# Even layer: the two mixers are placed between the units of the in-projection, and the out-projection begins with its attention half

## Time and profile before

| | us |
|---|---|
| median of 3 runs | 611.22 (611.0 to 614.2) |
| the profiled execution, its own time | 608.84 |
| span of its trace | 607.1 |
| PE busy over the span | 551.1 (91%) |
| DVE busy | 338.2 (56%) |
| ACT busy | 248.4 (41%) |
| POOL busy | 79.8 (13%) |

### The profile page before, as it was taken

One profiled execution on the slowest core, in us unless ns is written; L12 is line 12 of the kernel. 1 busy time (PEld: TensorE's weight loads), 2 busy tenths in 40 slices (PEclk: granted clock), 3 DMA queues, 4 the chain that ended last, 5 costly groups with the idle time before them and its releaser, 6 DMA issues.

```text
span 607.1 us, 12163 instructions
## 1 busy us (share of the span) xinstructions
PE 551.1 (91%) x5178; PEld 454.1 (75%) x5178; DVE 338.2 (56%) x601; ACT 248.4 (41%) x470; POOL 79.8 (13%) x99
## 2 busy tenths in 40 slices
PE   6999987679989999978999999999989879999975
PEld 6999976679666654635998999899879766754631
DVE  3557659964543344337799655556646563344335
ACT  5556364435323332315654633443434433332311
POOL 6600253310100000002100380000110100000000
PEclk9999998879788999989999989999999989999989
DMA  9995300016979999999756342000013999999993
GB/s 326 269 369 182 119 2 1 0 70 235 406 274 412 408 362 412 409 409 362 250 188 207 91 158 70 1 3 4 1 70 112 397 366 399 408 401 411 409 408 123
DMA packets 55672, 144.23 MB, mean 238 GB/s; under 512 B 4276, under 2 KB 29072, under 8 KB 55488
## 3 DMA queue, kind: packets, MB, share of 16 engines
q1 hardware_dynamic: 54496, 141.88, 61.9%
q0 software_dynamic: 944, 1.48, 1.2%
q10 hardware_dynamic: 176, 0.07, 0.1%
HBM read 142.36 MB, written 1.05 MB: 236 GB/s over the span
## 4 chain that ended last, share of the span: by engine, by line
PE 78%; DVE 12%; ACT 5%; issue 3%; POOL 1%; DMA 1%; ACTq 0%; DVEq 0%
PE PS L1900 11%; PE PS L1861 7%; PE PS L530 7%; PE PS L532 7%; PE PS L531 6%; PE PS L1922 5%; PE PS L1936 4%; PE PS L566 3%; PE PS L568 3%; PE PS L567 3%; PE PS L1937 2%; PE PS L2199 2%; DVE WL L526 2%; PE PS L2220 2%; DVE SL L1146 2%
## 5 line engine op out<-in xcount | busy, mean ns | idle before, releaser
L526 DVE TENSOR_TENSOR WL<-RAW,WH 128x768 fp32r<-128x768 f32 (+2 forms) x96 | 84.7, 920 | 43.4 <-ACT WH L520 43.0
L530 PE MATMUL PS<-WH,HTH 128*128 128x384 f32 (+2 forms) x272 | 90.4, 332 | 3.1 <-DVE HTL L1138 1.4
L532 PE MATMUL PS<-WH,HTL 128*128 128x384 f32 (+2 forms) x272 | 89.1, 328 | 0.0
L531 PE MATMUL PS<-WL,HTH 128*128 128x384 f32 (+2 forms) x272 | 88.9, 327 | 0.0
L1138 DVE TENSOR_TENSOR X<-PS,X 128x512 f32<-128x512 f32 (+2 forms) x84 | 53.9, 664 | 52.2 <-PE PS L1937 36.1
L520 ACT ACTIVATE WH<-RAW 128x768 fp32r<-128x768 f32 (+2 forms) x96 | 71.2, 791 | 12.8 <-PE PS L532 10.1
L530 PEld LDWEIGHTS PS<-WH,HTH 128*128 128x128 f32 x272 | 52.0, 191 | 4.7 <-DVE HTL L1138 2.2
L531 PEld LDWEIGHTS PS<-WL,HTH 128*128 128x128 f32 x272 | 52.0, 191 | 0.0
L532 PEld LDWEIGHTS PS<-WH,HTL 128*128 128x128 f32 x272 | 51.8, 190 | 0.0
L901 ACT ACTIVATE SIL<-PS,MW 128x128 f32<-128x128 f32 x18 | 6.6, 367 | 110.4 <-PE PS L1900 100.8
L566 PE MATMUL PS<-HTH,WH 128*128 128x256 f32 x160 | 45.7, 286 | 0.2 <-DVE HTL L1146 0.2
(11 more groups left out here) (355 smaller groups left out, 1086.2 us busy)
## 6 DMA issues: line engine op xcount, KB each, us to landing
RAW<-moe_w_gate SPq DMA_DIRECT2D x32, 512.0 KB, 7.8
RAW<-moe_w_up SPq DMA_DIRECT2D x32, 512.0 KB, 8.4
RAW<-moe_w_down SPq DMA_DIRECT2D x32, 512.0 KB, 13.1
XG<-moe_w_gate SPq DMA_DIRECT2D x32, 512.0 KB, 8.9
XG<-moe_w_up SPq DMA_DIRECT2D x32, 512.0 KB, 10.0
XD<-moe_w_down SPq DMA_DIRECT2D x32, 512.0 KB, 14.0
RAW<-od_w_in SPq DMA_DIRECT2D x9, 1536.0 KB, 7.2
RAW<-ev_w_in SPq DMA_DIRECT2D x5, 1536.0 KB, 15.5
```

Of the source, the lines that this page charges most:

```text
L526: done(nc.vector.tensor_tensor(out=lo, in0=raw, in1=hi.bitcast(F32), op=ALU.subtract), "unit_lo")
L530: nc.tensor.matmul(ps, ah, bh, start=start, stop=False)
L531: nc.tensor.matmul(ps, ah, bl, start=False, stop=False)
L532: return nc.tensor.matmul(ps, al, bh, start=False, stop=stop)
```

```diff
...
-OUT_UNITS = ([(c, j) for c in range(3) for j in range(4)],
+OUT_UNITS = ([(c, j) for c in range(3) for j in (0, 1)] + [(c, j) for c in range(3) for j in (2, 3)],
...
+        def slot_at(i):
+
+            return i % SLOTS if i < slot_of[0, "out", 0] else (i + 1) % SLOTS
...
+            if layer == 0 and what == "in" and c >= 5:
+                return ((0, 1), (2, 3))[(c - 5) % 2][n]
...
+        A_PIECES = [(0, 0, 0), (1, 1, 1)]
+        B_PIECES = [(2, 2, 6), (3, 3, 7)]
...
-            done(nc.scalar.activation(hi, raw, ACT.Copy), "unit_hi")
+            done(nc.scalar.activation(hi, raw, ACT.Copy, scale=BCOLG if scaled(i, j) else 1.0), "unit_hi")
...
+            def softmax_exp(i):
+
+                act.wait_ge(sem("a_mx"), i + 1)
+                b = (4, 2)[i]
+                for n in range(8):
+                    c = 8 * i + n
+                    nc.scalar.activation(SB[:, i, n, :], PS[:, b + n // 4, (n % 4) * P:(n % 4 + 1) * P], ACT.Exp,
+                                         scale=ARQ[:, c:c + 1], bias=ANB[:, c:c + 1], accum_out=ADEN[:, c:c + 1])
+                done(nc.scalar.activation(ASM[:, 8 * i:8 * i + 8], ASM[:, 8 * i:8 * i + 8], ACT.Exp), "a_P")
...
+            split(3, 0, 1)
+            bounds_exp()
+            split(3, 2)
+            evacuate(0, 2)
+            split(3, 3)
+            split(4, 0, 1)
+            log_forget()
+            split(4, 2, 3)
+            act.wait_ge(sem("mask"), 3)
+            evacuate(0, 3)
+            split(5, 0, 1)
             b_exp(2)
+            split(5, 2, 3)
             b_exp(3)
-            for i in range(NT):
-                act.wait_ge(sem("a_D"), i + 1)
-                done(nc.scalar.activation(SB[:, i, :, :], SB[:, i, :, :], ACT.Exp), "a_P")
-            done(nc.scalar.activation(ASM, ASM, ACT.Exp), "a_P")
+            split(6, 0)
+            evacuate(0, 4)
+            qk_squares()
+            q_rows(0)
+            split(6, 1)
+            q_rows(1)
             b_exp(4)
-            for n in range(4):
-                act.wait_ge(sem("a_PT"), n + 1)
-                done(nc.scalar.activation(PTS[:, n // 2, 4 * (n % 2):4 * (n % 2) + 4, :],
-                                          PS[:, n, :].rearrange("p (h t) -> p h t", h=4), ACT.Copy), "a_PTS")
-            for L in range(5, 9):
-                b_exp(L)
-            act.wait_ge(sem("b_cp"), 7)
-            act.wait_ge(sem("b_mm"), 8)
-            done(nc.scalar.activation(AT[0:64, :, :, CH:].rearrange("p i h t -> p (i h) t"),
-                                      PS[0:64, 6, :].rearrange("p (n t) -> p n t", n=8), ACT.Copy), "b_off")
-            act.wait_ge(sem("b_mm"), 9)
-            done(nc.scalar.activation(AXB[:, :, :], PS[:, 4, :].rearrange("p (h t) -> p h t", h=4), ACT.Copy), "b_off")
-            act.wait_ge(sem("a_mix"), 2)
-            for n in range(OUT_AHEAD):
-                out_split(0, n)
-            for i in range(NT):
-                act.wait_ge(sem("b_O"), i + 1)
-                done(nc.scalar.activation(SQB[:, i, :, :], PS[:, 6 + i, :].rearrange("p (h n) -> p h n", h=4), ACT.Square), "b_sq")
-            lhs_hi(1)
-            act.wait_ge(sem("mix"), 2)
-            for n in range(OUT_AHEAD, 12):
-                out_split(0, n)
+            split(6, 2, 3)
+            k_rows()
+            b_exp(5)
+            evacuate(0, 5)
+            split(7, 0, 1)
+            swapped_values()
+            split(7, 2)
+            softmax_exp(0)
+            b_exp(6)
+            split(7, 3)
+            b_exp(7)
+            evacuate(0, 6)
+            out_splits(0, 1)
+            probs_T(0)
+            out_splits(2)
+            softmax_exp(1)
+            out_splits(3)
+            b_exp(8)
+            own_state()
+            evacuate(0, n0)
+            probs_T(1)
+            first_state()
+            out_splits(4)
+            lhs_hi(1, A_PIECES)
+            squares(0)
+            squares(1)
+            output_gate()
+            out_splits(5, 6, 7)
+            lhs_hi(1, B_PIECES)
+            out_splits(8, 9, 10, 11)
...
+            def first_factors():
+
+                dve.wait_ge(sem("b_rst"), 1)
+                m1 = odd(ML[:, 1, :])
+                for h in range(4):
+                    link(ts(m1[:, P * h:P * (h + 1), :], odd(TF[:, h, :]), LBC[:, h:h + 1], MUL, LBO[:, h:h + 1], ADD))
+                done(tt(m1, m1, odd(TQ[:, :, :].rearrange("p h t -> p (h t)")), MUL), "b_ml")
...
+            def softmax_max(i):
+
+                dve.wait_ge(sem("a_S"), i + 1)
+                b = (4, 2)[i]
+                c8 = slice(8 * i, 8 * i + 8)
+                mx, mx4 = AMX[:, c8], AMX[:, c8].rearrange("p (b a) -> p b a", b=2)
+                link(total(mx, PS[:, b:b + 2, :].rearrange("p a (h k) -> p (a h) k", k=P), ALU.max))
+                link(tt(mx, mx, ARQ[:, c8], MUL))
+                link(tt(mx4, mx4, sk, ALU.max))
+                link(tt(ASM[:, c8].rearrange("p (b a) -> p b a", b=2), sk, mx4, SUB))
+                done(ts(ANB[:, c8], mx, -1.0, MUL), "a_mx")
+
+            def softmax_norm(i):
+                dve.wait_ge(sem("a_P"), i + 1)
+                c8 = slice(8 * i, 8 * i + 8)
+                link(tt(ADEN[:, c8], ADEN[:, c8], ASM[:, c8], ADD))
+                link(nc.vector.reciprocal(ADEN[:, c8], ADEN[:, c8]))
+                done(tt(SB[:, i, :, :], SB[:, i, :, :], bc(ADEN[:, c8], 2, [P, 8, P]), MUL), "a_D")
...
-                done(nc.vector.copy_predicated(at8, bc(mask(L - 1), 1, [P, 8, P]),
-                                               PS[:, b:b + 2, :].rearrange("p i (h t) -> p (i h) t", h=4)), "b_cp")
+                c = 2 ** L
+                sh = [P, 8, P // c, c // 2]
+                m1 = mask(L - 1).rearrange("p (m c) -> p m c", c=c)[:, :, c // 2:]
+                done(nc.vector.copy_predicated(at8.rearrange("p n (m c) -> p n m c", c=c)[:, :, :, c // 2:],
+                                               m1.unsqueeze(1).to_broadcast(sh),
+                                               PS[:, 6 + L % 2, :].rearrange("p (n m c) -> p n m c", n=8, c=c // 2)), "b_cp")
...
+            split(3, 0, 1)
+            bounds()
+            split(3, 2, 3)
+            keys_and_queries()
+            split(4, 0, 1)
+            first_factors()
+            scan()
+            diagonal()
+            split(4, 2, 3)
+            b_factors(2)
+            split(5, 0, 1)
+            b_factors(3)
+            split(5, 2)
+            b_place(1)
+            qk_sums()
+            split(5, 3)
+            split(6, 0)
+            b_place(2)
+            b_factors(4)
+            normed_keys()
+            split(6, 1)
+            b_factors(5)
+            split(6, 2, 3)
+            softmax_max(0)
+            split(7, 0)
+            b_place(3)
+            split(7, 1)
+            b_place(4)
+            softmax_norm(0)
+            split(7, 2)
+            b_factors(6)
+            split(7, 3)
+            softmax_max(1)
+            b_place(5)
+            b_factors(7)
+            out_splits(0)
+            b_place(6)
+            softmax_norm(1)
+            b_factors(8)
+            out_splits(1, 2, 3, 4)
+            lhs_lo(1, A_PIECES)
+            head_sums(0)
+            head_sums(1)
+            gated_rows(0)
+            gated_rows(1)
+            out_splits(5, 6, 7)
+            lhs_lo(1, B_PIECES)
+            out_splits(8, 9)
+            out_add(0, 0)
+            out_splits(10, 11)
+            out_add(0, 1)
...
+            def units(c, *js):
+                for j in js:
+                    if j == 0:
+                        pe.wait_ge(sem("proj_ev"), bank_free(0, "in", c, NT))
+                    project_unit(pe, 0, "in", c, j)
...
+                m, c = ML[:, L % 2, :], 2 ** L
                 for i in range(NT):
                     for h in range(4):
                         fr = m[:, h * T + i * P:h * T + (i + 1) * P]
-                        last = mm(PS[:, b + i, h * P:(h + 1) * P], fr, fr, start=True, stop=True)
+                        n = 4 * i + h
+                        last = mm(PS[:, 6 + L % 2, CH * n:CH * (n + 1)].rearrange("p (m c) -> p m c", c=c // 2),
+                                  KH[:, h, i * P:(i + 1) * P] if L == 1 else fr,
+                                  fr.rearrange("p (m c) -> p m c", c=c)[:, :, c // 2:], start=True, stop=True)
...
+            def attention_T():
+
+                pe.wait_ge(sem("a_PTS"), 2)
+                pe.wait_ge(sem("a_vs"), 2)
+                pe.wait_ge(sem("proj_ev"), proj_total[0])
+                for g in range(2):
+                    out4 = PS[:, g, :].rearrange("p (a t) -> p a t", a=2)
+                    for i in range(NT):
+                        for half in range(2):
+                            v = VS if (i, half) == (1, 0) else TA[:, i, 640:768]
+                            ts = slice((2 * i + half) * CH, (2 * i + half + 1) * CH)
+                            for par in range(2):
+                                n = 4 * par + 2 * g
```

(219 more changed lines are left out.)

324 lines of the change are left out of this document (100 added, 224 removed).

## The result

The kernel after takes 591.37 us (median of 5 runs, 590.52 to 591.6) against 611.22 us before (611.0 to 614.2), a ratio of 0.966 (0.963 to 0.968): 19.9 us less. The span of the profiled execution is 589.3 us, before it was 607.1 us: 17.8 us less, as the profiled execution of before (608.84 us) was 2.4 us quicker than its median.

The account below looks back on a forecast made before the run. The prediction took TensorE to bound the two stages laid together. At most some 24 us could go, less 5 us for waits in the fixed lists, leaving about 19 us: 592 us, between 584 and 602 us 8 times in 10.

Parts of the forecast that it names:

- TensorE bounds the two stages laid together: In-projection and mixers together: TensorE sets the time, its mixer work falling from 39 us to about 28 us.
- At most 24 us can go at the seam: Between in-projection and out-projection, 52.6 us: at most some 24 us go, less 5 us for fixed-list waits, leaving about 19.
- The gain reaches the end: After the out-projection: the about 19 us saved should reach the kernel's end, since the expert layer's loads move with it.
- The wait from the first state's product to the out-projection: Before the out-projection: the 12.4 us wait (116.7 to 129.1) is covered by six attention units of 2.1 us.
- The six placements of the levels into the decay matrix: VectorE's mixer work: six placements of 1.31 us should halve, saving 4 us.
- Splits stuck behind mixer waits starve TensorE: In the twenty units: TensorE starves 3 us each, 60 us against 52.6 gained, ending about 618 us; slower given 0.04.

## Why the prediction was right, and where a step of it was not

The main cause of the measured gain of 19.9 us is that TensorE no longer stands still around the even layer's mixers, and two orders of work bring that about: the mixers' pieces between the units of the in-projection, and the attention half of the out-projection first. With the mixers put back behind the in-projection the kernel took 599.6 us in place of 591.4, with the out-projection kept waiting for the recurrence's half 600.0 us, and with both undone 610.4 us, ratio 1.000 (0.997 to 1.003) to the kernel before. By the traces the out-projection ended 22.8 us earlier than before, and 13.7 us of that go when both orders are undone.

- *TensorE bounds the two stages laid together: its waits go, and its mixer work shrinks from 39 to about 28 us.* Right. Between 36 us and the router its waits on other engines fell from 15.1 us to 3.8 us, and from 75 to 120 us it was busy for 44.7 of 45 us, against 33.4 before. The clock rose with it, from 0.89 and 0.90 to 1.00, as forecast. The stretch from the first product of chunk 3 of the in-projection, behind which the mixers' pieces begin, to the out-projection took 70.4 us (36.2 to 106.5). If the projection's part of it is the 39.7 us that it took before (36.8 to 76.5), then 3.8 us of waits and an estimated 27 us of mixer work are left, near the forecast.
- *At most 24 us can go at the seam, and 5 us are taken off for waits in the fixed lists, so 19 us.* The 19 us were too low: the out-projection's end came 22.8 us earlier. The lists cost one wait, 3.6 us for the normed keys, whose 4.15 us power function on GpSimd stands in the chain, and slower products behind it, with a clock of 0.89 over 15 us. TensorE's waits hold none for a weight split.
- *The gain reaches the end, since the expert layer's loads move with the out-projection.* This is the step that failed. It holds for layer 0, whose first expert product also came 22.8 us earlier (174.3 and 151.5 us), not for layer 1. The change shifts the weight slots there, so that the first load of the second expert layer waits for the slot that comes free last. The products of gate and up took 100.8 us in place of 95.0; with the loads issued in the order of the slots they took 95.1 us. That the total came out so near the forecast 592 us is in part luck: 19 us, too few at the seam, met 5 us given back that were not foreseen.
- *The wait from the first state's product to the out-projection, 12.4 us, is covered by the six attention units.* Right in kind: with that undone alone TensorE waited 5.9 us there and the kernel took 8.7 us longer. The 12.4 us were not all to be won, as they hold the recurrence's own products too: 4.8 us are left in the kernel after, without a wait.
- *The six placements of the levels into the decay matrix halve and save 4 us.* They went from 1307 to 912 ns, which saves 2.4 us: the first two, on runs of 1 and 2 columns, still take 1.3 us, the others 0.7 us. On TensorE the compact form saved next to nothing: at full clock sixteen level products took 2.00 us with 64 columns and 2.05 us with 128. In the serial order it did not help at all: with the compact form alone put into the kernel before, the kernel took 613.8 us, against 610.6 us without it.
- *Splits stuck behind mixer waits starve TensorE, 618 us.* It did not come to that. VectorE was full for one stretch (14.65 of 15 us from 45 to 60 us), but TensorE had work throughout it.

That the cheaper mixer work is worth about 9 us at the seam is read from one trace: with both orders undone, the end of the out-projection still came 9.1 us before that of the kernel before. At the end of the launch nothing of it was left. From the second expert layer's first product to the end 5.6 us went to the held-back loads. The other 3 us went between the two expert layers, at a lower clock in two stretches (0.91 against 0.96). That loss doesn't hang on the orders, as the kernel with both orders and reordered loads shows it too; what makes it is open. So, by this trace, the 610.4 us put the orders' share too high and that of the cheaper work too low.

## What to carry to other kernels

Where one engine is full in one stage and starves in the next, put the second stage's pieces between the first one's units: the starving work then costs the full engine little more than its own time, and the engine keeps its clock where no wait is left. After moving a buffer's slot, go through every queue that loads into it, in other layers too, and issue the loads in the order in which the slots come free. Work that is taken off an engine that waits anyway may bring nothing: the halved placements alone, in the serial order, left the kernel 3 us slower.

## What the runs showed of the hardware that was not expected

- TensorE's clock was lower with narrower products. With level products of 64 in place of 128 columns, in an order where TensorE waits between them, the granted clock from 90 to 105 us went from 0.89 to 0.54 of full speed, so for most of that stretch it was at the lower of its two levels, 1.2 in place of 2.4 GHz; sixteen of these products took 3.52 us there, against 2.00 us at 85 us in the same run. The Trainium skill, "TensorE: Matmul & The Clock Gate" (Part 1), says that the throttled state is the default and that activity lifts it. The windows of this kernel agree in part: 1.00 where TensorE was busy for all 15 us (45 to 60 us) and 0.54 where it was busy for 11.8, but also 1.00 where it was busy for 11.9 (75 to 90 us). That the fewer columns made the clock fall is not shown, as TensorE was busy for 11.0 of these 15 us before, at 0.89. Nor is it shown to be what made the kernel 3 us slower, as its out-projection ended only 1.8 us later.
- One wait of TensorE cost more than it lasted: 5.9 us, ahead of the out-projection, made the out-projection end 9.2 us later, with a clock of 0.77 in place of 1.00 in that stretch; behind it products of 384 columns took 0.32 us in place of 0.17 for some 4 us.
- VectorE and GpSimd slowed each other. While GpSimd subtracted logs, between 49 and 59 us, three of VectorE's products for the levels' factors took 1.38 to 1.53 us, against 0.68 us when GpSimd stood still (at 85 us), and GpSimd's subtraction up to 2.00 us against 1.04 us. The Trainium skill, "SBUF — State Buffer" (section Who interferes with whom), has a VectorE instruction with two SBUF inputs contend with a GpSimd instruction that reads SBUF; this is such a pair, and the rows agree.
- A predicated copy onto 512 columns took 1.3 us where the columns lay in runs of 1 or 2, and 0.7 us in runs of 4 to 32.
